# Splitting the RWKV output stage's PSUM banks and dependency keys by head half

## The edit

In S5, U's halves go to two banks (B and B+3) and O's halves to two banks (B+1 and B+2). The force marks are gone, and so are all of PE's waits on itself. The add that makes Utok is split in two, one for each half with a key of its own (Utok0, Utok1): by columns in prompt chunks, by partitions in the sample chunk. The copy of O to ot is split in two by partitions, with keys tmp10_par_0 and tmp10_par_1, which post reads both. Matmul counts stay.

```diff
@@ post @@
-            P.pool(CP(ob[:, N], ot[:, N]), r=[ko], w=[ka0])
+            P.pool(CP(ob[:, N], ot[:, N]), r=[ko + "_0", ko + "_1"], w=[ka0])
...
@@ scan_block, S5 @@
-                bU, kU = ps[B + 0], psk[B + 0]
+                bUs = [(ps[B + 0], psk[B + 0]), (ps[B + 3], psk[B + 3])]
+                bOs = [(ps[B + 1], psk[B + 1]), (ps[B + 2], psk[B + 2])]
                 if not sample:
                     for hh in range(2):
-                        P.pe(MM(bU[:, 64 * hh:64 * hh + 64], cWT[CB + c][SL(hh), :], M0b[SL(hh), :], True, True), r=[f"cWT{CB + c}", "M0b"], w=[kU], force=(hh == 1))
-                    P.dve(TT(Utok[:, :], bU[:, 0:128], cU0[CB + c][:, :], ALU.add), r=[kU, f"cU0{CB + c}"], w=["Utok"])
-                    ut, utk = Utok, "Utok"
+                        P.pe(MM(bUs[hh][0][:, 64 * hh:64 * hh + 64], cWT[CB + c][SL(hh), :], M0b[SL(hh), :], True, True),
+                             r=[f"cWT{CB + c}", "M0b"], w=[bUs[hh][1]])
+                    for hh in range(2):
+                        cs64 = slice(64 * hh, 64 * hh + 64)
+                        P.dve(TT(Utok[:, cs64], bUs[hh][0][:, cs64], cU0[CB + c][:, cs64], ALU.add), r=[bUs[hh][1], f"cU0{CB + c}"], w=[f"Utok{hh}"])
+                    ut, utks = Utok, ["Utok0", "Utok1"]
...
-                bO, kO = ps[B + 1], psk[B + 1]
                 for hh in range(2):
                     u = UB + 2 * c + hh; sl = SL(hh)
+                    bO, kO = bOs[hh]
                     out = bO[sl, 0:128]
                     if not sample:
-                        P.pe(MM(out, M0b[sl, :], AR_[sl, 1, CS(c)], True, False), r=["M0b", kAR], w=[kO], force=(hh == 1))
+                        P.pe(MM(out, M0b[sl, :], AR_[sl, 1, CS(c)], True, False), r=["M0b", kAR], w=[kO])
...
-                    P.pe(MM(out, ut[:, sl], uSB[u][:, 128:256], False, True), r=[utk, f"uSB{u}"], w=[kO])
+                    P.pe(MM(out, ut[:, sl], uSB[u][:, 128:256], False, True), r=[utks[hh], f"uSB{u}"], w=[kO])
...
-                P.act(CPA(ot[:, CS(c)], bO[:, 0:128]), r=[kO], w=[ko])
+                for hh in range(2):
+                    P.act(CPA(ot[SL(hh), CS(c)], bOs[hh][0][SL(hh), 0:128]), r=[bOs[hh][1]], w=[ko + f"_{hh}"])
```

More of the change, by code:

```diff
@@ L827, in build_nc @@
         TMp = lambda i, par: (tmps[i][:, par * 256:(par + 1) * 256], f"tmp{i}_{par}")
-        TKEYS = [f"tmp{i}" for i in range(NTMP)] + [f"tmp{i}_{p}" for i in range(NTMP) for p in range(2)]
+        TKEYS = [f"tmp{i}" for i in range(NTMP)] + [f"tmp{i}_{p}" for i in range(NTMP) for p in range(2)] + [f"tmp10_{p}_{h}" for p in range(2) for h in range(2)] + ["Utok0", "Utok1", "Utok2"]
         pc2 = sb("pc2", (128, 4))
@@ L928, in post @@
             P.act(ACTF(a1[:, N], a1[:, N], AF.Exp, scale=-0.5), r=[ka1], w=[ka1])
-            P.dve(TT(a0[:, N], ot[:, N], a2[:, N], ALU.subtract), r=[ko, ka2], w=[ka0])
+            P.dve(TT(a0[:, N], ot[:, N], a2[:, N], ALU.subtract), r=[ko + "_0", ko + "_1", ka2], w=[ka0])
             P.dve(TT(a0[:, N], a0[:, N], a1[:, N], ALU.mult), r=[ka0, ka1], w=[ka0])
@@ L1026, in scan_block @@
                         for b in range(NB):
-                            P.pe(MM(bU[SL(hh), 8 * b:8 * b + 8], Msb[SL(hh), b, :], cWT[CB + c][SL(hh), 8 * b:8 * b + 8], True, True),
-                                 r=["Msb", f"cWT{CB + c}"], w=[kU], force=(hh == 1 and b == 0))
-                    P.dve(TT(Utok[:, :], bU[:, 0:128], cU0[CB + c][:, :], ALU.add), r=[kU, f"cU0{CB + c}"], w=["Utok"])
+                            P.pe(MM(bUs[hh][0][SL(hh), 8 * b:8 * b + 8], Msb[SL(hh), b, :], cWT[CB + c][SL(hh), 8 * b:8 * b + 8], True, True),
+                                 r=["Msb", f"cWT{CB + c}"], w=[bUs[hh][1]])
+                    for hh in range(2):
+                        P.dve(TT(Utok[SL(hh), :], bUs[hh][0][SL(hh), 0:128], cU0[CB + c][SL(hh), :], ALU.add),
+                              r=[bUs[hh][1], f"cU0{CB + c}"], w=[f"Utok{hh}"])
                     pT = ps[B + 3][:, :].bitcast(BF16)
-                    P.pe(TR(pT[:, 0:128], Utok[:, :], identb[:]), r=["Utok", "identb"], w=[psk[B + 3]])
+                    P.pe(TR(pT[:, 0:128], Utok[:, :], identb[:]), r=["Utok0", "Utok1", "identb"], w=[psk[B + 3]])
                     P.act(CPA(Utok2[:, :], pT[:, 0:128]), r=[psk[B + 3]], w=["Utok2"])
-                    ut, utk = Utok2, "Utok2"
-                bO, kO = ps[B + 1], psk[B + 1]
+                    ut, utks = Utok2, ["Utok2", "Utok2"]
                 for hh in range(2):
                     u = UB + 2 * c + hh; sl = SL(hh)
+                    bO, kO = bOs[hh]
                     out = bO[sl, 0:128]
                     if not sample:
-                        P.pe(MM(out, M0b[sl, :], AR_[sl, 1, CS(c)], True, False), r=["M0b", kAR], w=[kO], force=(hh == 1))
+                        P.pe(MM(out, M0b[sl, :], AR_[sl, 1, CS(c)], True, False), r=["M0b", kAR], w=[kO])
                     else:
@@ L1042, in scan_block @@
                             P.pe(MM(bO[sl, 8 * b:8 * b + 8], Msb[sl, b, :], AR_[sl, 1, 8 * b:8 * b + 8], b == 0, False),
-                                 r=["Msb", kAR], w=[kO], force=(hh == 1 and b == 0))
+                                 r=["Msb", kAR], w=[kO])
                     P.pe(MM(out, tk[:, 3, sl], uSK[u][:, 128:256], False, False), r=[tkk, f"uSK{u}"], w=[kO])
-                    P.pe(MM(out, ut[:, sl], uSB[u][:, 128:256], False, True), r=[utk, f"uSB{u}"], w=[kO])
+                    P.pe(MM(out, ut[:, sl], uSB[u][:, 128:256], False, True), r=[utks[hh], f"uSB{u}"], w=[kO])
                 if not sample:
@@ L1051, in scan_block @@
                         P.pe(MM(out, tk[:, 2, sl], tk[:, 3, sl], True, False), r=[tkk], w=[kM])
-                        P.pe(MM(out, tk[:, 1, sl], ut[:, sl], False, True), r=[tkk, utk], w=[kM])
+                        P.pe(MM(out, tk[:, 1, sl], ut[:, sl], False, True), r=[tkk, utks[hh]], w=[kM])
                     P.dve(TT(Mtmp[:, :], bM[:, 128:192], Mst[:, j, :], ALU.add), r=[kM, "Mst"], w=["Mtmp"])
@@ L1057, in scan_block @@
                     mm3 = Mmask.unsqueeze(2).to_broadcast([128, NB, 128])
-                    P.dve(TT(Ubm[:], ut[:, :].unsqueeze(1).to_broadcast([128, NB, 128]), mm3, ALU.mult), r=[utk, "consts"], w=["Kb"])
+                    P.dve(TT(Ubm[:], ut[:, :].unsqueeze(1).to_broadcast([128, NB, 128]), mm3, ALU.mult), r=[utks[0], "consts"], w=["Kb"])
                     P.pool(TT(Vbm[:], tk[:, 3, :].unsqueeze(1).to_broadcast([128, NB, 128]), mm3, ALU.mult), r=[tkk, "consts"], w=["Vb"])
```

2 lines of the change are left out of this document (1 added, 1 removed).

## The program it belongs to

```python
def _wkv_step(S, inp):
    r, w, k, v, kk, a = inp
    sa = jnp.einsum('bhvk,bhk->bhv', S, kk)
    S = (S * w[:, :, None, :] - sa[..., None] * (kk * a)[:, :, None, :]
         + v[..., None] * k[:, :, None, :])
    o = jnp.einsum('bhvk,bhk->bhv', S, r)
    return S, o
...
    s_final, o = lax.scan(_wkv_step, wkv_state.astype(jnp.float32), seq)
...
    mean = jnp.mean(o, axis=-1, keepdims=True)
    var = jnp.mean(jnp.square(o - mean), axis=-1, keepdims=True)
    o = ((o - mean) * lax.rsqrt(var + GN_EPS) * ln_g.reshape(RWKV_HEADS, RWKV_HEAD)
         + ln_b.reshape(RWKV_HEADS, RWKV_HEAD))
    o = o + jnp.sum(r * k * r_k, axis=-1, keepdims=True) * v
```

## Where the time went without the edit

| | |
|---|---|
| Median of three runs | 3135.5 us (3131.81 to 3136.59) |
| Profiled execution, time | 3131.7 us |
| Profiled execution, span of the slowest core (core 5) | 3129.4 us |
| Spans of all cores | 3114.2 to 3129.4 us |
| PE, DVE, ACT, POOL busy (core 5) | 82%, 61%, 53%, 36% |
| RWKV phase of pass 0 and of pass 1 | about 80 to 1180 us and 1760 to 2720 us |

### Its profile

The page is one execution under the profiler, slowest core; times in us unless marked ns, Lnnn a source line. Parts: engine busy times, 40 slices in busy tenths (PEclk is TensorE's granted clock), DMA queues, the critical chain, the costliest instruction groups (busy, mean ns, idle before and its releaser), DMA issues.

```text
span 3129.4 us, 52274 instructions; the slowest of 8 cores (3114.2 to 3129.4 us)
## 1 busy us (share of the span) xinstructions
PE 2551.0 (82%) x17531; PEld 1440.3 (46%) x17531; DVE 1913.6 (61%) x5317; ACT 1673.4 (53%) x4245; POOL 1119.6 (36%) x2151
## 2 busy tenths in 40 slices
PE   3588878888888889999859367878878868899998
PEld 2345444554554455555445244444445445444443
DVE  2577787777778773543303378777777777634234
ACT  3566665756666572123632366676767667511242
POOL 0244454435444441223334044343343343302323
PEclk9676676767767678999859677776867676799999
DMA  7300010000001011344493700000000000144434
GB/s 173 65 15 15 15 28 15 15 15 15 15 14 28 15 28 37 68 83 72 77 167 77 176 14 1 15 14 1 15 14 1 15 14 1 28 71 72 90 55 121
DMA packets 66962, 138.39 MB, mean 44 GB/s; under 512 B 38153, under 2 KB 38338, under 8 KB 57222
## 3 DMA queue, kind: packets, MB, share of 16 engines
q0 software_dynamic: 20016, 94.64, 17.9%
q1 hardware_dynamic: 46678, 40.42, 4.5%
HBM read 213.85 MB, written 15.82 MB: 73 GB/s over the span
## 4 chain that ended last, share of the span: by engine, by line
PE 63%; DVE 14%; ACT 11%; DMA 6%; issue 3%; POOL 2%; SPq 0%; DVEq 0%; ACTq 0%; POOLq 0%
PE ps L261 61%; ACT L281 4%; DVE s_tmp L294 4%; ACT s_tmp L281 4%; DMA s_xt<-xall 3%; DVE s_tmp L291 3%; PE ps L264 2%; DMA s_tmp<-cv 2%; DVE s_KTb L291 1%; DVE s_memnT L291 1%; DVE s_tmp L302 1%; DVE s_acc L294 1%; DMA s_xt<-mem 1%; DVE s_tmp L288 1%; ACT s_acc L308 1%
## 5 line engine op out<-in xcount | busy, mean ns | idle before, releaser
L261 PE MATMUL ps<-s_xnT,s_ring 128*128 128x512 bf16 (+2 forms) x5256 | 1028.0, 335 | 42.3 <-ACT s_tmp L308 18.5
L261 PEld LDWEIGHTS ps<-s_xnT,s_ring 128*128 128x128 bf16 x5256 | 502.5, 105 | 412.8 <-issue 21.7
L291 DVE TENSOR_TENSOR s_U<-ps,s_U 128x128 bf16<-128x128 f32 x1568 | 411.8, 287 | 94.8 <-PE ps L261 84.3
L281 ACT ACT_TABLE_LOAD x292 | 374.6, 1283 | 52.6 <-DVE s_tmp L291 30.0
L281 ACT ACTIVATE s_tmp<-ps 128x512 f32<-128x512 f32 (+4 forms) x384 | 175.3, 471 | 384.3 <-PE ps L261 352.8
L308 ACT CAST s_qTs<-ps 128x256 bf16<-128x256 f32 (+1 forms) x808 | 295.1, 434 | 90.2 <-PE ps L261 88.3
L261 PE MATMUL ps<-s_U 128*128 128x128 bf16 x2304 | 303.8, 241 | 33.6 <-ACT s_U L308 32.8
L291 DVE TENSOR_TENSOR s_tmp<-s_tmp 128x256 f32<-128x256 f32 (+3 forms) x504 | 214.6, 431 | 132.9 <-ACT s_tmp L281 95.9
L308 ACT CAST s_U<-ps 128x256 bf16<-128x256 f32 x768 | 281.1, 450 | 24.2 <-PE ps L261 22.8
L261 PE MATMUL ps<-s_qTs 128*128 128x128 bf16 x1600 | 266.8, 279 | 7.3 <-DVE s_U L291 3.6
L291 DVE TENSOR_TENSOR s_tmp<-ps,s_tmp 128x512 f32<-128x512 f32 (+2 forms) x168 | 97.1, 588 | 278.8 <-PE ps L261 266.1
(11 more groups left out here) (190 smaller groups left out, 4398.7 us busy)
## 6 DMA issues: line engine op xcount, KB each, us to landing
s_ring<-wall POOLq DMA_DIRECT2D x74, 1024.0 KB, 9.6
s_xt<-xall SPq DMA_DIRECT2D x34, 512.0 KB, 5.8
y<-s_tmp SPq DMA_DIRECT2D x34, 256.0 KB, 6.6
s_acc<-swkv SPq DMA_DIRECT2D x16, 256.0 KB, 3.4
wkvs<-s_acc SPq DMA_DIRECT2D x16, 256.0 KB, 3.4
s_Kb<-ck POOLq DMA_DIRECT2D x16, 256.0 KB, 9.2
s_Vb<-cv POOLq DMA_DIRECT2D x16, 256.0 KB, 9.0
s_tmp<-ck POOLq DMA_DIRECT2D x16, 256.0 KB, 9.1
```

The source lines that it names most:

```text
L261: return _tag(lambda e: e.matmul(out, lhsT, rhs, start=start, stop=stop), out)
L281: fn = _tag(lambda e: e.activation(out=out, in_=in_, func=func, **kw), out)
L291: return _tag(lambda e: e.tensor_tensor(out=out, in0=in0, in1=in1, op=op), out)
```

## Forecast, written ahead of the run

No engine is full in the RWKV phase, a web of short waits; PE's main line has 52% and 58% of the chain there. Terms -17 -20 +4 +6 -2 +3 = -26 us took 3135.5 to 3109.5, say 3110; range 3082 to 3142.

## On the chip

New time over old: 0.9976, so close to no change.

The changed kernel takes 3127.9 us (median of 41 runs) where the kernel before takes 3135.3 (42 runs): a ratio of 0.9976, with a 95% interval of 0.9966 to 0.9986. That is 7.5 us faster, where 25.5 were forecast.

What follows compares the result with a forecast made beforehand.

Steps and rivals of the forecast that it cites:

- the sample chunk: Eight sample chunks: 16 matmuls run ahead of S4, one more add and copy each on the path; -2 us (-8 to +4).
- the granted clock: Quick and slow pairs differ in clock; a quarter of 32 pairs changing kind makes 22 us either way, moving no centre.
- Table loads: ScalarE at pass 1's pair borders: the scheduler's new order drops a net 24 loads; -20 us, between 12 and 29 gained.
- Loads off the path: Rival at pair borders: VectorE is late at once, so the loads' 20 us go and -6 stays; 3130 us, chance 0.20.
- PE's waits: Weight loads idle on PE's own semaphore, 31.9 us at 55% of the chain, go; -17 us (nothing to 32 gained).
- banks: Second halves share banks with S4, so S5's first chunk waits until chunk 1's results are copied; +3 us (0 to 40).
- bank sharing gives back what the waits took: Variant under loads off the path: the halves stay as serial as before; 3123 us, no chance of its own.
- Splits: Utok adds on VectorE, +4 us (0 to 21), and output copies on ScalarE, +6 us (0 to 36), each made two.
- All row halves overlap: Rival: 256 second halves of U and O vanish, -32 for -17, loads at their cap; -50 us, 3085, chance 0.15.
- Slower: Rival in quick pairs: bank wait, copy and half adds lengthen the second block's S5; +21 us, 3157, chance 0.15.
- The signs to look for: No PE self-waits, about 268 loads, doubled copies, most pass 1 pairs 2 to 3 us shorter, pass 0 gaining less per pair.

Runs made afterwards that it cites:

- The last kernel: Changed kernel with sample chunks as before and the scheduler told which functions share a table: pass 0 1072.1 us, pass 1 824.6, ratio to the kernel before 0.9932.

## Afterwards

### Why the prediction was wrong

**The step that failed is the sample chunk.** It was forecast at -2 us (-8 to +4), on the ground that 16 matmuls would leave the path and an add and a copy come onto it. It cost 15.5 us. The other terms sum to -24 us, and the kernel that has them without the sample edits is 21 us faster than before (0.9932, interval 0.9884 to 0.9981; stages: -3.8 and -18.3). Of the 18 us by which the forecast was off, 17.5 are this step. The working priced the instructions of the chunk, and on them it was not far off (1.4 us for the two extra). It had no term for the other order of the whole pass with which the scheduler answers the edit. That this order, and not O's second bank, costs the time is the reading that fits best and is not shown for this kernel: PE's idle time, where a wait for a bank would appear, grew by 2 us only, and the busy time of the same matmuls by 11. That shows in the granted clock, which I had called a term that widens the range and moves no centre. This was the second part of the same error.

**Table loads, -20: nearly right.** 24 went, all from pass 1, and ScalarE's order at the borders changed as forecast. In the order of before 26 are worth 14 us, in that of after 28 are worth 36. The forecast stands between. "Loads off the path" is refuted.

**PE's waits, -17, and banks, +3: both were sized too simply.** In the new order the waits are worth 61 us, not 17 and not the 32 of the bound: the term counted idle weight loads and left out the overlap of the halves and the clock. The bank keys with the waits kept cost about 71 us (65.5 + 5) where 0 to 40 was allowed. These two were measured in different orders, and the second has the waits' price in its own order in it, so they may not be added up as terms. That they largely cancel is inferred: -61, +71, -14 to -36 for the loads and +19 for the splits come to +15 to -7 us, and -22 was measured. The rival "bank sharing gives back what the waits took" had such a cancelling, with both at about a quarter of these sizes. The right total of the prompt edits thus seems to hide two errors of opposite sign.

**Splits, +4 and +6: too low.** The stages give 7.5 and 11.5 us, 19 in place of 10, inside both ranges. Shares of the chain priced them. That they lie on the path more often than that, at a pair's border, would explain it; no run shows it.

**All row halves overlap:** for U the overlap came in full, 0.20 us for two where it was 0.46. The rule cited from the Trainium skill, "TensorEngine Tiling (Array Packing)", section Key Properties, agrees with this row. O's halves stand apart in the new order, side by side in 8 of 128 chunks. The rival's -32 us for the waits is nearer to the 61 of the run than my -17. The 50 us in all did not come.

**Slower (+21):** not seen in pass 1, whose rows it was read from. Pass 0 did grow by 11.7 us; with the sample chunks left as before it did not. **The signs to look for:** no row of PE's own waits, 268 loads and doubled copies came as said. Pass 1's pairs became 1.2 us shorter on the mean, less than the 2 to 3 of the forecast, and pass 0 became longer where it was to gain a little. VectorE's idle time at the border did not go, and a wait of 1.84 us behind a doubled copy stands there.

**What stays open:** why one order of pass 0 lets the clock rise later than another. The runs show that the longest orders of pass 0 go with a lower clock at nearly the same busy share, not what in the order starts it. Nor was O's bank separated from the reordering in the sample chunk. The last kernel shows only that a reordering can cost as much. Open too is what brought PE's 20 us more of idle time in pass 0: they are there with the sample chunks left as before as well (200.1 us), where less busy time outweighs them.

### What to carry to other kernels

Where a greedy scheduler sets the order, an edit's price is that of the order it provokes: price the instructions, then apply the edit region by region (here pass by pass, and prompt against sample chunks) and keep only those that pay. Large terms can cancel, so a right total is no proof of its parts. When time is lost at an unchanged busy share of TensorE, compare matmuls per stretch and the granted clock before looking for a wait.

### What the hardware showed unexpectedly

- Two 64x64 matmuls of 0.20 us each on different row halves, written to two banks, start 0.003 us apart and together take 0.20 us.
- Waits of PE on itself with 28 us of visible idle time made the two passes 61 us longer, at a granted clock of 0.67 for 0.72 in pass 1. The Trainium skill, "TensorE: Matmul & The Clock Gate", part 1, has the clock follow how busy the engine has recently been. The clock and these small gaps moved in that sense here.
- The same table load of 1283 ns was worth 0.53 us in one order and 1.30 in another, with the reserve made above.
- With the prompt chunks split, pass 0, with the same matmuls and PE 81 to 82% busy, took from 1040 to 1072 us by its order and its sample chunks.
